# Ring chunks of 2 MB in 8 slots in place of 1 MB in 16: a weight-streaming decoder layer on eight cores

## Chip, cores and metric

One Trainium2 chip, all 8 cores. Each core runs the same program on its own 64 tokens of the 512 and reads all the weights for itself; there is no exchange between cores. The time is device microseconds of the slowest core. The profile is of one execution, and its rows are of the slowest core (core 5) where no other is named.

## What is computed

One layer of a decoder with three parallel branches and a SwiGLU block, all in 32-bit floats (BATCH 1, SEQ 512, D_MODEL 1024, D_FF 2816):

```python
h = rms_norm(x, pre_mix_g)
q, k, v, u_pool, u_conv, g_logits = split(h @ w_in)
attn = moba_attention(q, k, v, rel_bias) @ w_attn_o      # block-sparse, causal, relative bias
pool = pool_mixer(u_pool, w_pool_g, pool_scale) @ w_pool_o
conv = conv_module(u_conv, ...) @ w_conv_o               # GLU, depthwise 31, LayerNorm, swish
gates = sigmoid(g_logits + b_gate)
x = x + rms_norm((gates0*attn + gates1*pool + gates2*conv) @ w_out, post_mix_g)
gt, up = split(rms_norm(x, pre_ffn_g) @ w_ffn_in)
x = x + rms_norm((silu(gt) * up) @ w_ffn_out, post_ffn_g)
```

With 512 keys and blocks of 256, the attention sees every earlier key.

## The kernel before

The program is written engine by engine, with semaphores by hand. K and V are computed for all 512 tokens, everything else for the core's own 64 (conv and pool for 96, with a halo).

SyncE (SP) issues the large transfers, all on one queue, in one order. First x and w_k in five groups, then w_v in two; these fill x_raw and kv_raw. Then the list STREAM, the weights of everything else in the order of use: q, conv, pool, gate_pool, gate_conv, gate_attn, branch, out, then gate and up of the three feed-forward units ff0 to ff2, then down. An entry (name, kk, width) is one transfer: kk tiles of 128 rows of a weight, side by side, so that each of the 128 partitions gets one row of kk x width floats. Transfer c goes into slot c % SLOTS of the ring, 16 slots of 8 KB per partition, 1 MB per slot. The end of the list is finer: nine "down" of 1 MB, three "down_end" of half an MB, two "down_cut" of a quarter. Before issuing, SP waits:

```python
if c >= SLOTS:
    sp.wait_ge(chunk_used, c - SLOTS + 1)
elif c >= SLOT_K:
    sp.wait_ge(kv_step, 4 * (c - SLOT_K + 1))
```

The last four slots of the ring lie on kv_raw, the 16 tiles of the K and V weights; kv_step counts the tiles that the K and V matmuls have used. chunk_used counts the ring chunks that PE has used.

PE (TensorE) computes K (L707), V (L722), then takes the ring's chunks in order: chunk(c) waits until the transfer has landed in full (ring_full of its slot), halves issues two matmuls for one tile (the two halves of the output columns, L672), and the chunk's last matmul adds one to chunk_used. near_unit (L758) does conv and pool. Between them stand the transposes, the scores (L791), the attention (L821) and small sums. After the feed-forward units, down(u, pairs) multiplies ffT by the w_ffn_out chunks into bank 6, and down_last takes the finer chunks at the end. After that a sum of squares (ACT L494, PE L884), a power on POOL (L357) and two scalings on DVE (L664), and the output goes out in two halves (L276).

ACT, DVE and POOL convert what PE leaves in PSUM: scaling, softmax, taps of the convolution, norms, gates. Three smaller kinds of transfers run beside the stream: the bias rows (ACT queue, L399), the gate rows (POOL queue, L323), which DVE spreads over the partitions (L540) before it copies qT (L547), and the gain rows for the last norm, which SP issues ahead of the last 1-MB "down".

Of the kernel before, what the change touches and what calls it, by code (L numbers as in the profile page):

```python
# [28 lines left out]
D_MODEL = 1024  # L29
# [4 lines left out]
KT = D_MODEL // P  # L34
HALF = D_MODEL // 2
# [27 lines left out]

STREAM = ([("q", 4, 512)] * 2 + [("conv", 4, 512)] * 2 + [("pool", 8, 256)] +
          [("gate_pool", 2, 1024)] * 4 + [("gate_conv", 2, 1024)] * 4 + [("gate_attn", 2, 1024)] * 4 +
          [("branch", 2, 1024)] * 4 + [("out", 2, 1024)] * 4 +
          [(f"ff{u}_{part}", 2, 2 * n) for u, (_, n) in enumerate(FF_UNITS) for part in ("gate", "up") for _ in range(4)] +
          [("down", 2, 1024)] * 9 + [("down_end", 1, 1024)] * 3 + [("down_cut", 1, 512)] * 2)
FIRST, AFTER = {}, {}
# [15 lines left out]

SLOTS = 16
SLOT_K = SLOTS - 4


def build(nc, x_keys, w_k, w_v, stream, pad_in, gate_rows_in, gain_rows_in, vecs, pool_share, rel_bias, onehot_in, w_pool_g, out):  # L90
    base = 16512

    def at(name, kb_offset, shape, dtype=F32, rows=P):
        return nc.alloc_sbuf_tensor_at(name, [rows] + shape, dtype, offset=base + int(kb_offset * 1024))


    ring = at("ring", 0, [SLOTS, 2048])
    kv_raw = at("kv_raw", 8 * SLOT_K, [16, 512])

    A = 8 * SLOTS  # L100
    x_raw = at("x_raw", A, [KT, SEQ])
# [73 lines left out]
    with ExitStack() as ctx:  # L175
# [45 lines left out]
        d_made, pool_y_full, poolT_made = sem("d_made"), sem("pool_y_full"), sem("poolT_made")  # L221

        mix_made, mix_turned, mixT_made = sem("mix_made"), sem("mix_turned"), sem("mixT_made")
        ssq_made, ssq_full, ms_late_made, rs_late_made = (
# [20 lines left out]
        @block.sync  # L245
        def _(sp):
            for g, (k0, k1) in enumerate(K_GROUPS):
                def rows(src):
                    return bass.AP(src.tensor, src.offset + k0 * P * SEQ, [[(k1 - k0) * SEQ, P], [1, (k1 - k0) * SEQ]])

                sp.dma_start(x_raw[:, k0:k1, :], rows(x_keys)).then_inc(x_full[g], 16)
                sp.dma_start(kv_raw[:, k0:k1, :], rows(w_k)).then_inc(wk_full[g], 16)
            for j in range(2):
                sp.dma_start(kv_raw[:, 8 + 4 * j:12 + 4 * j, :], w_v[j]).then_inc(wv_full[j], 16)
            seen = {}
            for c, (name, kk, width) in enumerate(STREAM):
                i = seen[name] = seen.get(name, -1) + 1
                slot = c % SLOTS
                if c >= SLOTS:

                    sp.wait_ge(chunk_used, c - SLOTS + 1)
                elif c >= SLOT_K:

                    sp.wait_ge(kv_step, 4 * (c - SLOT_K + 1))
                if c == FIRST["down_end"] - 1:

                    sp.wait_ge(gain_ffn_zero, 1)
                    sp.dma_start(gain_ffn[0:P:16, 0:384], gain_rows_in[:, 1, 0:384]).then_inc(gain_ffn_full, 16)
                    sp.dma_start(gain_ffn[0:P:32, 384:480], gain_rows_in[0:8:2, 1, 384:480]).then_inc(gain_ffn_full, 16)
                    for r in range(2):  # L270
                        sp.dma_start(gain_ffn[32 * r:P:64, 480:HALF], gain_rows_in[2 * r:8:4, 1, 480:HALF]).then_inc(gain_ffn_full, 16)
                sp.dma_start(ring[:, slot, 0:kk * width], stream[name][i]).then_inc(ring_full[slot], 16)

            for cols in CUT:
                sp.wait_ge(out_ready, cols.stop // CUT[0].stop)
                sp.dma_start(out[:, cols], x1[:, cols]).then_inc(out_stored, 16)  # L276
            sp.wait_ge(out_stored, 16 * len(CUT))
# [219 lines left out]
        def _(dve):  # L497
# [108 lines left out]
            dve.wait_ge(gate_made, 3)  # L606
            dve.wait_ge(chunk_used, FIRST["branch"] + 1)
            dve.wait_ge(prob_turned, PAIRS)
            dve.scalar_tensor_tensor(mix_a[:, :], gate[:, 1, :], 1.0, bank[1][:, :], ALU.add, ALU.mult).then_inc(dve_step, 1)
            steps += 1  # L610
            dve.wait_ge(chunk_used, FIRST["branch"] + 2)
            link(dve.scalar_tensor_tensor(mix_b[:, :], gate[:, 2, :], 1.0, bank[2][:, :], ALU.add, ALU.mult))
# [55 lines left out]
        def _(pe):  # L668
# [172 lines left out]
            for k in range(KT):  # L841
                if k % 2 == 0:
                    w = chunk(c + k // 2)
                if k == 4:
                    pe.wait_ge(conv_diag_made, 1)
                    pe.matmul(bank[0][:, 320:320 + OWN], ones[0:OWN, :], diag[0:OWN, 0, 0:OWN], start=True, stop=True)\
                        .then_inc(conv_row_full, 1)
                ins = halves(bank[3], HALF, own[k], w[:, k % 2, :], k == 0, k == KT - 1)
                if k % 2:
                    ins.then_inc(chunk_used, 1)  # L850

            b0 = FIRST["branch"]

            def branch(c, dst, lhsTs, first, last):
                w = chunk(c)
                for i in range(2):
                    ins = halves(dst, HALF, lhsTs[i], w[:, i, :], first and i == 0, last and i == 1)
                ins.then_inc(chunk_used, 1)
                return ins

            pe.wait_ge(gate_summed, 2)
            branch(b0, bank[1], [poolT[:, c, :] for c in range(2)], True, True)
            pe.wait_ge(convT_made, 1)
            branch(b0 + 1, bank[2], [convT[:, c, :] for c in range(2)], True, True)
            pe.wait_ge(attnT_made, 2)
            branch(b0 + 2, bank[4], [attnT[:, p, :] for p in (0, 1)], True, False)
            branch(b0 + 3, bank[4], [attnT[:, p, :] for p in (2, 3)], False, True)

# [42 lines left out]

            def down(u, pairs):
                pe.wait_ge(ffT_made, u + 1)
                for j in range(pairs):
                    w = chunk(FIRST["down"] + 4 * u + j)
                    for h in range(2):
                        ins = halves(bank[6], HALF, ffT[:, u, j, h, :], w[:, h, :], (u, j, h) == (0, 0, 0), False)
                    ins.then_inc(chunk_used, 1)

            def down_last():  # L920

                u = len(FF_UNITS) - 1
                for i, (j, h) in enumerate([(1, 0), (1, 1), (2, 0)]):
                    w = chunk(FIRST["down_end"] + i)
                    halves(bank[6], HALF, ffT[:, u, j, h, :], w[:, 0, :], False, False).then_inc(chunk_used, 1)
                for i, cols in enumerate(CUT):
                    w = chunk(FIRST["down_cut"] + i)
                    halves(bank[6][:, cols], HALF // 2, ffT[:, u, 2, 1, :], w[:, 0, :], False, i == 1).then_inc(chunk_used, 1)
# [5 lines left out]
            turn_ff(1)  # L934
            down(0, 4)
            turn_ff(2)
            down(1, 4)
            down(2, 1)
            down_last()
# [122 lines left out]
```

## Time and profile before

| what | value |
|---|---|
| median of 2 runs | 216.16 us (215.81 to 216.5) |
| the profiled execution | 215.47 us |
| its span, slowest core (cores 211.5 to 213.7) | 213.7 us |
| PE busy | 188.2 us, 88% |
| DVE, ACT, POOL busy | 21%, 19%, 17% |
| read from HBM by the core | 67.37 MB, 317 GB/s over the span |
| share of the SP queue (q1) of the 16 DMA engines' time | 92.2% |

The execution's own time is 1.8 us longer than the span; this lies around the first and the last instruction. A busy share is an average over stages that have different limits, so the rows further below go by stage. PE is TensorE's matmuls, PEld its weight loads, SPq the issuing of SyncE. PEclk is the granted clock of TensorE as a share of 2.4 GHz. The DMA share is the mean busy share of the core's 16 DMA engines.

### The profile page before, as it was taken

What the parts mean: (1) busy time and instruction counts of PE and PEld (TensorE: products, weight loads), DVE (VectorE), ACT (ScalarE), POOL (GpSimd) and SP (SyncE); (2) the same over time, 40 slices, a digit from 0 to 9 for tenths busy, and PEclk for the clock granted to TensorE, in tenths of its full rate; (3) what the DMA queues carried; (4) which work ended last, traced back from release to release, by engine and by line L of the source; (5) the groups of instructions that cost most, each with busy time, mean ns of one, the idle gap of its engine ahead of it and who ended that gap; (6) DMA issues with size and microseconds to landing.
All of it is one profiled execution on the core that took longest, in us unless ns stands there. A gap on an engine that the chain in (4) does not pass through costs nothing.

```text
span 213.7 us, 2042 instructions; the slowest of 8 cores (211.5 to 213.7 us)
## 1 busy us (share of the span) xinstructions
PE 188.2 (88%) x809; PEld 75.4 (35%) x809; DVE 44.5 (21%) x102; ACT 40.9 (19%) x81; POOL 35.5 (17%) x54
## 2 busy tenths in 40 slices
PE   8999999999999999999997959999996576586590
PEld 3344444444445363536332313333332122021120
DVE  0132000025400068962045040011110101001003
ACT  3446705301006065322210020000110101000001
POOL 7655400010006009842000010100000000000001
PEclk9999999999999999999999996999999999999997
DMA  6999999999999999999999999999999999999801
GB/s 144 294 308 338 356 342 342 350 350 322 376 341 356 307 360 336 351 330 340 341 344 344 348 339 350 322 334 329 351 352 329 340 353 344 330 344 341 303 35 49
DMA packets 12662, 68.17 MB, mean 319 GB/s; under 512 B 2051, under 2 KB 3052, under 8 KB 5996
## 3 DMA queue, kind: packets, MB, share of 16 engines
q1 hardware_dynamic: 11120, 67.39, 92.2%
q10 hardware_dynamic: 1020, 0.54, 1.1%
q0 software_dynamic: 512, 0.11, 0.4%
q8 instruction: 6, 0.10, 0.3%
q14 instruction: 4, 0.03, 0.1%
HBM read 67.37 MB, written 0.26 MB: 317 GB/s over the span
## 4 chain that ended last, share of the span: by engine, by line
PE 61%; issue 34%; DVE 2%; POOL 1%; ACT 1%; POOLq 0%; DVEq 0%
PE bank L672 22%; PE bank L722 13%; PE bank L707 13%; PE bank L758 5%; PE bank L699 2%; PE bank L821 1%; PE bank L800 1%; PE bank L791 1%; PE bank L743 0%; PE bank L875 0%; DVE mix_a L617 0%; PE bank L735 0%; DVE mix_b L616 0%; ACT junk L466 0%; POOLq L175 0%
## 5 line engine op out<-in xcount | busy, mean ns | idle before, releaser
L672 PE MATMUL bank<-ring,xT 128*64 128x512 f32 (+1 forms) x192 | 41.7, 581 | 5.6 <-DMA ring<-in_ff_up_dram 3.7
L672 PE MATMUL bank<-ring,ffT 128*64 128x512 f32 (+1 forms) x92 | 21.2, 585 | 10.0 <-DMA ring<-in_down_dram 9.8
L722 PE MATMUL bank<-kv_raw,x_raw 128*128 128x512 f32 x64 | 28.2, 594 | 0.0
L707 PE MATMUL bank<-x_raw,kv_raw 128*128 128x512 f32 x64 | 27.9, 594 | 0.0
L672 PE MATMUL bank<-ring,h_own 128*64 128x512 f32 (+1 forms) x128 | 25.2, 542 | 0.0
L672 PEld LDWEIGHTS bank<-ring,xT 128*64 128x64 f32 x192 | 13.9, 140 | 31.4 <-issue 21.0
L707 PEld LDWEIGHTS bank<-x_raw,kv_raw 128*128 128x128 f32 x64 | 12.1, 190 | 15.8 <-issue 15.8
L722 PEld LDWEIGHTS bank<-kv_raw,x_raw 128*128 128x128 f32 x64 | 12.0, 190 | 14.5 <-issue 14.3
L672 PEld LDWEIGHTS bank<-ring,ffT 128*64 128x64 f32 x92 | 5.8, 135 | 24.5 <-DMA ring<-in_down_dram 11.6
L672 PEld LDWEIGHTS bank<-ring,h_own 128*64 128x64 f32 x128 | 9.1, 137 | 13.8 <-issue 12.7
L373 ACT ACTIVATE kv_raw<-kv_raw,vec 128x512 f32<-128x512 f32 x16 | 10.9, 721 | 9.5 <-DMA kv_raw<-in_w_k_dram 8.8
L357 POOL TENSOR_TENSOR stat<-stat 128x1 f32<-128x1 f32 x1 | 0.6, 567 | 71.1 <-DVE stat L622 71.1
L758 PE MATMUL bank<-ring,h_own 128*96 128x512 f32 (+1 forms) x32 | 10.7, 488 | 0.0
L315 POOL TENSOR_TENSOR ss<-ss,sq 128x512 f32<-128x512 f32 x6 | 7.6, 1270 | 5.0 <-ACT sq L382 4.6
L477 ACT ACTIVATE ff_tanh<-bank,stat 128x512 f32<-128x512 f32 (+1 forms) x3 | 2.0, 653 | 29.4 <-PE bank L672 19.0
L483 ACT ACTIVATE ffT<-bank 128x512 f32<-128x512 f32 (+1 forms) x3 | 1.7, 562 | 28.5 <-PE bank L908 28.5
L672 PE MATMUL bank<-ring,mixT 128*64 128x512 f32 x32 | 7.1, 595 | 0.0
L512 DVE COPY h_own<-x_raw 128x96 f32<-128x96 f32 x8 | 3.8, 490 | 14.7 <-DMA x_raw<-in_x_keys_dram 14.7
L758 PEld LDWEIGHTS bank<-ring,h_own 128*96 128x96 f32 x32 | 5.1, 163 | 4.8 <-issue 4.1
L699 PE MATMUL bank<-ones 128*128 128x512 f32 x6 | 5.3, 1053 | 1.0 <-DVE ones L507 1.0
L243 POOL TENSOR_TENSOR taps<-u_conv,vec 128x1984 f32<-128x1984 f32 x1 | 4.1, 4112 | 12.1 <-DVE u_conv L556 12.1
L519 DVE TENSOR_REDUCE stat<-bank 128x4 f32<-128x512 f32 x1 | 0.7, 691 | 25.4 <-PE bank L730 25.4
(155 smaller groups left out, 137.8 us busy)
## 6 DMA issues: line engine op xcount, KB each, us to landing
ring<-in_down_dram SPq DMA_DIRECT2D x9, 1024.0 KB, 29.7
ring<-in_ff_gate_dram SPq DMA_DIRECT2D x8, 1024.0 KB, 21.7
ring<-in_ff_up_dram SPq DMA_DIRECT2D x8, 1024.0 KB, 24.8
ring<-in_gate_pool_dram SPq DMA_DIRECT2D x4, 1024.0 KB, 32.6
ring<-in_gate_conv_dram SPq DMA_DIRECT2D x4, 1024.0 KB, 34.5
ring<-in_gate_attn_dram SPq DMA_DIRECT2D x4, 1024.0 KB, 19.1
ring<-in_branch_dram SPq DMA_DIRECT2D x4, 1024.0 KB, 14.1
ring<-in_out_dram SPq DMA_DIRECT2D x4, 1024.0 KB, 14.7
```

The lines of the kernel that those rows point to most:

```text
L243: return engine.tensor_tensor(taps[c][:, :, :], windows, w, ALU.mult)
L315: pool.tensor_tensor(ss[:, :], ss[:, :], sq[:, k, :], ALU.add).then_inc(sq_added, 1)
L373: act.activation(kv_raw[:, i, :], kv_raw[:, i, :], ACT.Copy, scale=vec[:, k:k + 1]).then_inc(w_scaled, 1)
L512: dve.tensor_copy(h_own[:, k, :], x_raw[:, k, NEAR_TOK - 1::-1]).then_inc(near_kept, 1)
L672: ins = pe.matmul(dst[64 * h:64 * h + 64, 0:n], lhsT, w[:, h * n:(h + 1) * n], start=start, stop=stop)
L699: pe.matmul(bank[7][:, :], ones[:, :], ones[:, :].unsqueeze(1).broadcast_to([P, 4, P]), start=True, stop=True)
L707: ins = pe.matmul(bank[p][:, :], kv_raw[:, k, p * P:(p + 1) * P], x_raw[:, k, :], start=k == 0, stop=k == KT - 1)
L722: ins = pe.matmul(bank[4 + t][:, :], x_raw[:, k, toks], kv_raw[:, KT + k, :], start=k == 0, stop=k == KT - 1)
L758: ins = pe.matmul(dst[0:NEAR_TOK, 0:n], near[k], w[:, i, :], start=k == 0, stop=k == KT - 1)
L791: ins = pe.matmul(bank[4 + 2 * g + odd][64 * half:64 * half + 64, :], qT[r, QT_PLACE[p], :], kT[r, p, :], start=True, stop=True)
L800: ins = pe.transpose(bank[4 + p][:, k * P:(k + 1) * P], prob[:, p, k * P:(k + 1) * P], ident[:, :])
L821: ins = pe.matmul(bank[ATTN_BANK[i]][64 * odd:64 * odd + 64, p * OWN:(p + 1) * OWN], v_tok[:, k, head * HEAD:(head + 1) * HEAD], probT[:, ...
```

## The change

Two neighbouring 1-MB transfers become one of 2 MB, with rows of 16 KB per partition; the 768-KB ones of ff2 become 1.5 MB with rows of 12 KB. "pool" stays at 1 MB. Of the nine 1-MB "down", eight become four and the ninth is a list entry of its own, down_mid; down_end and down_cut stay. By the list, 35 transfers are left of 63. The ring has 8 slots of 16 KB per partition, the same bytes; two slots lie on kv_raw, and wait for 8 and 16 tiles of it. The bytes and the matmuls are the same, and so is their order. A chunk counts as used after four tiles (eight for q and conv). The first branch chunk now holds both the pool and the conv projection, so a new semaphore, branch_made, tells DVE that the pool half is done.

```diff
-STREAM = ([("q", 4, 512)] * 2 + [("conv", 4, 512)] * 2 + [("pool", 8, 256)] +
-          [("gate_pool", 2, 1024)] * 4 + [("gate_conv", 2, 1024)] * 4 + [("gate_attn", 2, 1024)] * 4 +
-          [("branch", 2, 1024)] * 4 + [("out", 2, 1024)] * 4 +
-          [(f"ff{u}_{part}", 2, 2 * n) for u, (_, n) in enumerate(FF_UNITS) for part in ("gate", "up") for _ in range(4)] +
-          [("down", 2, 1024)] * 9 + [("down_end", 1, 1024)] * 3 + [("down_cut", 1, 512)] * 2)
+STREAM = ([("q", 8, 512), ("conv", 8, 512), ("pool", 8, 256)] +
+          [("gate_pool", 4, 1024)] * 2 + [("gate_conv", 4, 1024)] * 2 + [("gate_attn", 4, 1024)] * 2 +
+          [("branch", 4, 1024)] * 2 + [("out", 4, 1024)] * 2 +
+          [(f"ff{u}_{part}", 4, 2 * n) for u, (_, n) in enumerate(FF_UNITS) for part in ("gate", "up") for _ in range(2)] +
+          [("down", 4, 1024)] * 4 + [("down_mid", 2, 1024)] + [("down_end", 1, 1024)] * 3 + [("down_cut", 1, 512)] * 2)
...
-SLOTS = 16
-SLOT_K = SLOTS - 4
+SLOTS = 8
+SLOT_K = SLOTS - 2
...
-    ring = at("ring", 0, [SLOTS, 2048])
-    kv_raw = at("kv_raw", 8 * SLOT_K, [16, 512])
-
-    A = 8 * SLOTS
+    ring = at("ring", 0, [SLOTS, 4096])
+    kv_raw = at("kv_raw", 16 * SLOT_K, [16, 512])
+
+    A = 16 * SLOTS
...
-                    sp.wait_ge(kv_step, 4 * (c - SLOT_K + 1))
+                    sp.wait_ge(kv_step, 8 * (c - SLOT_K + 1))
...
-            dve.wait_ge(chunk_used, FIRST["branch"] + 1)
+            dve.wait_ge(branch_made, 1)
...
-            dve.wait_ge(chunk_used, FIRST["branch"] + 2)
+            dve.wait_ge(chunk_used, FIRST["branch"] + 1)
...
-                if k % 2 == 0:
-                    w = chunk(c + k // 2)
+                if k % 4 == 0:
+                    w = chunk(c + k // 4)
...
-            def branch(c, dst, lhsTs, first, last):
-                w = chunk(c)
-                for i in range(2):
-                    ins = halves(dst, HALF, lhsTs[i], w[:, i, :], first and i == 0, last and i == 1)
-                ins.then_inc(chunk_used, 1)
-                return ins
+            def branch(w, dst, lhsTs, made):
+                for i, lhsT in enumerate(lhsTs):
+                    ins = halves(dst, HALF, lhsT, w[:, i, :], i == 0, i == len(lhsTs) - 1)
+                ins.then_inc(made, 1)
...
-            def down(u, pairs):
+            def down(u):
                 pe.wait_ge(ffT_made, u + 1)
-                for j in range(pairs):
-                    w = chunk(FIRST["down"] + 4 * u + j)
-                    for h in range(2):
-                        ins = halves(bank[6], HALF, ffT[:, u, j, h, :], w[:, h, :], (u, j, h) == (0, 0, 0), False)
+                for g in range(2):
+                    w = chunk(FIRST["down"] + 2 * u + g)
+                    for i in range(4):
+                        j, h = 2 * g + i // 2, i % 2
+                        ins = halves(bank[6], HALF, ffT[:, u, j, h, :], w[:, i, :], (u, j, h) == (0, 0, 0), False)
                     ins.then_inc(chunk_used, 1)
 
             def down_last():
 
                 u = len(FF_UNITS) - 1
+                pe.wait_ge(ffT_made, u + 1)
+                w = chunk(FIRST["down_mid"])
+                for h in range(2):
+                    ins = halves(bank[6], HALF, ffT[:, u, 0, h, :], w[:, h, :], False, False)
+                ins.then_inc(chunk_used, 1)
```

The weights are laid out to match on the host, so each transfer reads one contiguous piece of HBM, before and after.

## Rows read from the trace of the kernel before

**Rows 1.** The page's first line.

```profile
span 213.7 us, 2042 instructions; the slowest of 8 cores (211.5 to 213.7 us)
```

**Rows 2.** PE's waits on DMA: who, for what: us in total, times, longest.

```profile
PE bank L672 <- DMA ring<-in_down_dram: 9.8, 9, 1.6
PE bank L672 <- DMA ring<-in_ff_up_dram: 3.7, 4, 1.5
```

**Rows 3.** Stretches: length, PE, PEld, DVE, ACT, POOL busy, PEclk, DMA share, GB/s.

```profile
26.00:64.00 38.00, 38.00 (x106) 17.12 (x104) 6.88 (x21) 5.10 (x9) 1.05 (x1) 1.00 1.00 347
...
156.00:170.00 14.00, 10.17 (x54) 3.27 (x50) 1.30 (x2) 1.18 (x2) 0.00 (x0) 1.00 0.99 337
170.00:200.00 30.00, 20.17 (x93) 6.20 (x95) 1.33 (x3) 1.09 (x2) 0.00 (x0) 1.00 1.00 343
200.00:203.00 3.00, 1.44 (x10) 0.33 (x8) 0.00 (x0) 0.00 (x0) 0.00 (x0) 1.00 0.77 272
203.00:208.00 5.00, 4.83 (x28) 1.47 (x24) 0.00 (x0) 0.00 (x0) 0.00 (x0) 1.00 0.09 36
```

**Rows 4.** Timeline of PE: start, us, line, operation, count, [idle before and releaser].

```profile
158.61 1.51 PE L672 MATMUL bank<-ring,xT 128*64 128x384 f32 x8
...
198.99 1.94 PE L672 MATMUL bank<-ring,ffT 128*64 128x512 f32 x8 [0.82 <-DMA ring<-in_down_dram]
202.49 3.70 PE L672 MATMUL bank<-ring,ffT 128*64 128x512 f32 x16 [1.56 <-DMA ring<-in_down_dram]
206.36 1.96 PE L672 MATMUL bank<-ring,ffT 128*64 128x512 f32 x12 [0.17 <-DMA ring<-in_down_end_dram]
```

**Rows 5.** SP's DMA queue, packets, MB, share: 110:150, 157:168, 205.12:205.72, 207.00:207.25.

```profile
q1 hardware_dynamic: 1854, 13.48, 99.2%
...
q1 hardware_dynamic: 683, 3.72, 98.9%
...
q1 hardware_dynamic: 4, 0.02, 6.6%
...
q1 hardware_dynamic: 3, 0.01, 6.3%
```

**Rows 6.** Timelines of PE on core 0, core 7 and core 1, in this order.

```profile
171.66 1.59 PE L672 MATMUL bank<-ring,xT 128*64 128x384 f32 x8 [2.00 <-DMA ring<-in_ff_up_dram]
...
183.33 2.62 PE L672 MATMUL bank<-ring,ffT 128*64 128x512 f32 x8 [2.12 <-DMA ring<-in_down_dram]
...
180.09 1.94 PE L672 MATMUL bank<-ring,ffT 128*64 128x512 f32 x8 [2.15 <-DMA ring<-in_down_dram]
```

**Rows 7.** Stretches behind these idles, core 0, 7 and 1, columns as in rows 3.

```profile
173.00:176.40 3.40, 3.13 (x11) 0.89 (x10) 0.00 (x0) 0.00 (x0) 0.00 (x0) 0.50 0.98 352
...
184.50:188.00 3.50, 3.05 (x8) 0.53 (x6) 0.00 (x0) 0.00 (x0) 0.00 (x0) 0.52 0.99 335
...
180.00:184.00 4.00, 3.24 (x14) 0.97 (x16) 0.00 (x0) 0.00 (x0) 0.00 (x0) 1.00 0.97 352
```

**Rows 8.** Timeline of SP's issues: start, us until issued, count.

```profile
32.15 0.44 SPq L272 DMA_DIRECT2D ring<-in_gate_conv_dram  x1
...
64.53 2.22 SPq L272 DMA_DIRECT2D ring<-in_gate_attn_dram  x2
68.15 0.33 SPq L272 DMA_DIRECT2D ring<-in_branch_dram  x1
```

**Rows 9.** DMA issues: count, KB each, median us to landing (first row: the issue at 32.15).

```profile
ring<-in_gate_conv_dram SPq DMA_DIRECT2D x1, 1024.0 KB, 35.0
...
bias<-near_sb ACTq DMA_DIRECT2D x8, 48.0 KB, 10.9
...
gate<-in_gate_rows_dram POOLq DMA_DIRECT2D x4, 6.0 KB, 6.3
```

**Rows 10.** Timelines of DVE (first row) and PE before the scores.

```profile
75.71 0.01 DVE L540 LOAD_MASK_SELECT gate<-gate  x1 [19.01 <-DMA gate<-in_gate_rows_dram]
...
79.60 1.95 PE L791 MATMUL bank<-kT,qT 64*64 64x512 f32 x16
```

More of the change, by code:

```diff
@@ L221, in build @@
         d_made, pool_y_full, poolT_made = sem("d_made"), sem("pool_y_full"), sem("poolT_made")
+        branch_made = sem("branch_made")
         mix_made, mix_turned, mixT_made = sem("mix_made"), sem("mix_turned"), sem("mixT_made")
@@ L847, in _ @@
                         .then_inc(conv_row_full, 1)
-                ins = halves(bank[3], HALF, own[k], w[:, k % 2, :], k == 0, k == KT - 1)
-                if k % 2:
+                ins = halves(bank[3], HALF, own[k], w[:, k % 4, :], k == 0, k == KT - 1)
+                if k % 4 == 3:
                     ins.then_inc(chunk_used, 1)
             b0 = FIRST["branch"]
-            def branch(c, dst, lhsTs, first, last):
-                w = chunk(c)
-                for i in range(2):
-                    ins = halves(dst, HALF, lhsTs[i], w[:, i, :], first and i == 0, last and i == 1)
-                ins.then_inc(chunk_used, 1)
-                return ins
+            def branch(w, dst, lhsTs, made):
+                for i, lhsT in enumerate(lhsTs):
+                    ins = halves(dst, HALF, lhsT, w[:, i, :], i == 0, i == len(lhsTs) - 1)
+                ins.then_inc(made, 1)
             pe.wait_ge(gate_summed, 2)
-            branch(b0, bank[1], [poolT[:, c, :] for c in range(2)], True, True)
+            w = chunk(b0)
+            branch(w[:, 0:2, :], bank[1], [poolT[:, c, :] for c in range(2)], branch_made)
             pe.wait_ge(convT_made, 1)
-            branch(b0 + 1, bank[2], [convT[:, c, :] for c in range(2)], True, True)
+            branch(w[:, 2:4, :], bank[2], [convT[:, c, :] for c in range(2)], chunk_used)
             pe.wait_ge(attnT_made, 2)
-            branch(b0 + 2, bank[4], [attnT[:, p, :] for p in (0, 1)], True, False)
-            branch(b0 + 3, bank[4], [attnT[:, p, :] for p in (2, 3)], False, True)
+            branch(chunk(b0 + 1), bank[4], [attnT[:, p, :] for p in range(PAIRS)], chunk_used)
             def turn_cut(banks, src, made, turned):
@@ L934, in _ @@
             turn_ff(1)
-            down(0, 4)
+            down(0)
             turn_ff(2)
-            down(1, 4)
-            down(2, 1)
+            down(1)
             down_last()
@@ L1005 @@
         "w_v": chunks(w_in[:, 2 * ATT:3 * ATT], plain, 4).reshape(2, P, 4, ATT),
-        "q": chunks(w_in[:, 0:ATT], plain, 4),
-        "conv": chunks(w_in[:, COL_CONV:COL_GATE], plain, 4),
+        "q": chunks(w_in[:, 0:ATT], plain, 8),
+        "conv": chunks(w_in[:, COL_CONV:COL_GATE], plain, 8),
         "pool": chunks(w_in[:, COL_POOL:COL_CONV], plain, 8),
-        "branch": chunks(np.concatenate([a["w_pool_o"][0], a["w_conv_o"][0], a["w_attn_o"][0]], axis=0), plain, 2),
-        "out": chunks(a["w_out"][0], TURNED, 2),
+        "branch": chunks(np.concatenate([a["w_pool_o"][0], a["w_conv_o"][0], a["w_attn_o"][0]], axis=0), plain, 4),
+        "out": chunks(a["w_out"][0], TURNED, 4),
         "vecs": np.concatenate(
@@ L1019 @@
     for i, name in enumerate(("gate_attn", "gate_pool", "gate_conv")):
-        feeds[name] = chunks(w_in[:, COL_GATE + i * D_MODEL:COL_GATE + (i + 1) * D_MODEL], plain, 2)
+        feeds[name] = chunks(w_in[:, COL_GATE + i * D_MODEL:COL_GATE + (i + 1) * D_MODEL], plain, 4)
     down_order = []
@@ L1023 @@
         for part, off in (("gate", 0), ("up", DFF)):
-            feeds[f"ff{u}_{part}"] = chunks(a["w_ffn_in"][0][:, off + b:off + b + 2 * n], TURNED, 2)
+            feeds[f"ff{u}_{part}"] = chunks(a["w_ffn_in"][0][:, off + b:off + b + 2 * n], TURNED, 4)
         down_order += [(b + h * n) // P + j for j in range(n // P) for h in range(2)]
-    feeds["down"] = chunks(a["w_ffn_out"][0], down_order[:-4], 2)
+    feeds["down"] = chunks(a["w_ffn_out"][0], down_order[:16], 4)
+    feeds["down_mid"] = chunks(a["w_ffn_out"][0], down_order[16:18], 2)
     feeds["down_end"] = chunks(a["w_ffn_out"][0], down_order[-4:-1], 1)
```

## The prediction

> **What bounds the kernel now.** I read the page first, then PE's waits, its timeline, and the stretches. The page [rows 1] gives a span of 213.7 us on core 5. PE is busy most of it, and this misleads. PE's waits [rows 2] for data are in one place: 9.8 + 3.7 = 13.5 us for ring transfers of the "down" and "ff_up" weights. In the timeline [rows 4] the row at 158.61 us, the first chunk of ff2, is the last one without a wait: up to there PE sets its own pace with the weights already in the ring, and from there it waits for nearly each chunk. The stretches [rows 3], of the five that cover 26 to 200 us the two with the highest and the lowest rate and the last, show the other side: the DMA engines are busy 0.99 to 1.00 of the time at 337 to 347 GB/s, in every stage, whatever PE does. So the stream is one unbroken run, and the program ends a fixed time after it: the last matmul of "down" is done at 206.36 + 1.96 = 208.32 us, the span is 213.7, so 5.4 us of norms and output that the change doesn't touch. One more thing is to be seen in [rows 3]: from 200 to 203 us the share is 0.77, from 203 to 208 only 0.09, that is 1.4 engines of 16. The last 5 us belong to one late engine; a transfer lands when its last row is there, so that engine's own work sets the end.
>
> It follows how the parts are to be costed: what PE or the small transfers lose before 158 us is hidden by the 13.5 us that PE waits later, and only two things count: the time the stream takes, and what PE has left when it ends.
>
> **Part by part.**
>
> *Fewer, longer rows.* I count 63 transfers in the old list and 35 in the new. Each of the 28 that go had 128 rows, 8 for each of 16 engines. What a row costs beside its bytes can be read where one engine is alone [rows 5]: 4-KB rows from 205.12 us take 6.6% x 16 x 0.60 us / 4 = 158 ns each, 2-KB rows from 207.00 us 6.3% x 16 x 0.25 us / 3 = 84 ns. Twice the bytes cost 74 ns more, so 10 ns are the row's own. That makes 28 x 8 x 10 ns = 2.2 us per engine, with a completion packet each (at no more than 10 ns) 2.5 us: the most that can be gained if the engine is the limit. The other end comes from rows under load: 8-KB rows from 110 to 150 us cost 99.2% x 16 x 40 us / 13.48 MB = 47.1 ns per KB (386 ns each), 6-KB rows from 157 to 168 us 98.9% x 16 x 11 us / 3.72 MB = 46.8. Alone, an 8-KB row would cost 84 + 3 x 74 = 306 ns, 37.4 per KB. So a fifth of the time under load is waiting for something else, which can hide the row's own cost: 10 ns apiece should make the shorter rows dearer by 0.4 ns per KB, and they are 0.3 cheaper. So the gain may be nothing. Read as a trend, the 0.3 of 47.1 is a loss of 0.6% for a third more bytes in a row, 1.5% for twice the bytes, and of the 181 us from 26 to 207 in which the ring's transfers run 2.7 us. Ends -2.5 and +2.7. I take -1.2, half of the gain, because the 10 ns is measured cleanly and the 0.3 ns lies within the spread of the stages.
>
> *Coarser landings at the end.* PE can start a chunk when all of it is there. Today the second MB of the last pair of "down" is multiplied from 198.99 us [rows 4], the first before that; after the change both start at 198.99. Behind them stand down_mid (a 1-MB chunk, as today), three half MB and two cuts, unchanged. By the rows: 3.70 us for the 16 matmuls of the pair, 3.70 for the 16 of the mid chunk and the first two end chunks, 1.96 for the rest: 198.99 + 3.70 + 3.70 + 1.96 = 208.35 us, against 208.32 today. So the finer tail of the list just absorbs it: +0.0 us on this core, with no slack left.
>
> *The clock.* With 2 MB per landing, one lands each 2.097 / 0.343 = 6.1 us (the rate of 170 to 200 us, [rows 3]) and PE works 3.70 of them, so it idles 2.4 us at a time. Before, idles of 2 us and more in this stretch occur three times on the eight cores [rows 6]: 2.00 us on core 0, 2.12 on core 7, 2.15 on core 1. Behind the first two the granted clock went to half (1.2 GHz) some 1.2 us into the next chunk [rows 7], at 0.50 for 3.40 us on core 0 and at 0.52 over 3.50 on core 7; on core 1 it stayed at full speed. Between chunks this is free. Behind the last landing it isn't: 3.4 us at half speed do 1.7 us of work, and nothing is left to absorb the other 1.7. Bounds 0 and +1.7. I take +1.2: idles longer than any of these recur on every core and the slowest of eight counts, but part of a low stretch may fall in the idle itself. The Trainium skill, in "TensorE: Matmul & The Clock Gate", section "HAM oscillation — how this bites in real kernels", describes the same pattern: a kernel whose matmuls per tile are shorter than its wait for the next tile starts every tile at the low clock. By that rule the full 1.7 would be due; two of the three idles here agree, core 1 doesn't.
>
> *Slots.* Eight slots of 2 MB hold what sixteen of 1 MB held, but a slot comes free only when all of it is used, and the 1 MB of "pool" takes a whole one. Today two MB of "gate_attn" are on their way behind "gate_conv" before K and V are done; after, slot 7 waits for kv_step 16, so what follows "gate_conv" is issued only at 64.53 us [rows 8]. "gate_conv" lands at 32.15 + 35.0 = 67.2 us [rows 8, 9], so the late engine goes on without a gap, 2.7 us ahead; engines up to 5 us ahead of it (the tail of [rows 3]) run dry for 5 - 2.7 = 2.3 us, with 0.4 of issue 2.7. The next issue comes at 68.15, when q is used, against data that last at 3.1 us per MB until 73.4, and later ones are in time likewise. Cost 0, since the late engine sets the end; at worst, if the dry time of the early ones counted in full, +2.7.
>
> *Edits with one answer.* The semaphore branch_made stands in for one count of chunk_used behind the same matmul, and PE takes the same matmuls in the same order: nothing. A pair of "ff1" may land up to one MB, 3 us, later than PE wants its first half; the 13.5 us hide that. SP issues the loads of gain_ffn ahead of down_mid, as before of the ninth "down"; DVE needs them only for the last norm.
>
> *Small transfers in the same engines.* The gate rows of the POOL queue hold DVE until 75.71 us; three shuffles and the copy of qT follow, and the scores start at 79.60 [rows 10]. The gate rows take 6.3 us to land, the bias rows of the ACT queue 10.9 [rows 9]. If each waits behind rows twice as long, at worst they take twice as long, up to 10.9 us later. Less than the 13.5 us again; without that cover it would cost that much.
>
> **Sum.** Profiled execution 215.47 us (span 213.7 and 1.8 around it): -1.2 for rows, +0.0 for the tail, +1.2 for the clock, 0 for slots: 215.5. The median of the runs shown lies 0.7 above that execution, so 216.2.
>
> **Rivals.**
> - All of the row cost is gained, and the clock holds: 216.2 - 2.5 = 213.7. For it: the engines are never idle. Against: 6-KB rows are no dearer than 8-KB rows.
> - The clock falls behind the last landing on the slowest core, and rows gain nothing: 216.2 + 1.7 = 217.9, slower than before. It decides once PE idles over about 2 us ahead of the last pair. For it two of three idles, against it core 1.
> - The ring runs dry at 64.5 us and the loss stays: 216.2 + 2.7 = 218.9. Against it: most engines end 5 us early.
> - Long rows are in each other's way: +2.7 and the clock's 1.2, 220.1 or more. Only the 0.3 ns speaks for it.
> - The waiting is per row, not per byte. An 8-KB row waits 386 - 306 = 80 ns; with half as many rows 40 of each 386 go, 10%; on 54 of the ring's 58 MB, of 181 us, that is 17 us: 199. Against it: a 6-KB row would then cost 232 + 80 = 312 ns, 50.8 per KB, and it costs 46.8. The Trainium skill, in "SBUF — State Buffer", section "The DMA setup-cost knee", says that larger transfers move faster, 341 GB/s at 1 MiB and 395 at 4 MiB; by that rule 2 MiB lies near 370, an estimate, and the stream is some 8% shorter. The share of 0.99 in [rows 3] leaves no pause between transfers that larger ones could save.
>
> **How the numbers follow.** My forecast has 0.55, the rivals in their order 0.15, 0.13, 0.06, 0.05 and 0.06. Without the last three (0.17) the cases reach from 213.7 to 217.9; with half a microsecond for what one run differs from the next, 213.2 to 218.4. About 2% is what a measurement of this kernel can tell from no change: below 211.8 lies the last rival and little else, 0.07; above 220.5 part of the fourth and what I don't see, 0.06; between them 0.87.
>
> **What would show it.** Right: a DMA share of 0.99 at 337 to 347 GB/s in the same stretches; PE's waits for "down" in half as many pieces of about 2.4 us; a granted clock of 0.50 in several stretches behind 160 us on most cores; the last matmul within 208.3 + 1.7 and - 2.5 us. A DMA share under 0.9 between 64 and 70 us would be the dry ring. Wrong: a rate in the long stretches that changes by over 1.5%, either way, or a PE with over 2 us of work when the last cut has landed.

## The result, and the profile after

The change costs 3.9 us: 219.63 us (median of 11 runs, 218.67 to 228.47) against 215.78 (10 runs), ratio 1.0179 [1.0153, 1.0206]. All ratios leave out slow executions, in which some cores ran at a lower clock and the time was several per cent longer, such as the one of 228.47 us. The forecast of 216.2 was too low, and the time lies above its range. The profiled execution took 219.63 us, its span is 217.8, 4.1 more than in [rows 1].

The cores of the kernel after, with span and mean granted clock:

```profile
core 4: 214.0 us, clock 0.984
core 5: 216.8 us, clock 0.966
core 6: 217.8 us, clock 0.877
core 7: 217.8 us, clock 0.873
```

All cores are longer, and two more so, at a lower clock. Where the first part comes from, the page shows at a glance: what the DMA engines moved in each of 40 slices.

```profile
GB/s 145 275 318 366 351 337 337 361 334 344 375 217 334 302 309 343 326 343 367 338 325 358 340 349 343 352 346 340 328 346 361 327 347 355 340 319 336 217 18 48
```

The twelfth slice (59.9 to 65.3 us) has 217 GB/s. The stretches of the same core (6) answer to [rows 3], columns as there:

```profile
62.00:64.00 2.00, 2.00 (x6) 0.76 (x4) 0.00 (x0) 0.00 (x0) 0.00 (x0) 1.00 0.78 210
64.00:66.00 2.00, 2.00 (x17) 1.06 (x16) 0.00 (x0) 1.46 (x3) 1.38 (x1) 1.00 0.76 143
66.00:68.00 2.00, 2.00 (x20) 1.15 (x16) 0.00 (x0) 1.45 (x3) 1.76 (x4) 1.00 0.83 265
...
70.00:85.00 15.00, 13.43 (x62) 6.37 (x62) 6.18 (x19) 5.27 (x13) 2.43 (x1) 1.00 0.99 324
85.00:110.00 25.00, 25.00 (x168) 11.77 (x164) 13.02 (x19) 5.46 (x14) 10.76 (x15) 0.82 1.00 340
110.00:156.00 46.00, 42.18 (x153) 13.68 (x154) 8.92 (x21) 4.57 (x11) 1.51 (x4) 0.77 1.00 345
156.00:196.00 40.00, 40.00 (x174) 13.94 (x172) 3.35 (x5) 2.46 (x4) 0.00 (x0) 0.81 1.00 340
...
203.00:206.00 3.00, 3.00 (x14) 0.90 (x12) 0.00 (x0) 0.00 (x0) 0.00 (x0) 0.81 0.55 193
206.00:208.00 2.00, 2.00 (x10) 0.65 (x8) 0.00 (x0) 0.00 (x0) 0.00 (x0) 0.81 0.20 81
```

From 62 to 68 us the share is 0.76 to 0.83 and the rate 143 to 265 GB/s. From 70 to 85 us the share is 0.99 again, but the rate only 324: the engines are busy, and their rows take longer. From 85 us on it is as in the kernel before. Over the eight cores' rows 62 to 70 us has 241 GB/s (188 to 280) where before has 344 (341 to 348), 70 to 85 us 316 for 338; from 85 us on no stretch differs by more than 4 GB/s. So 8 us x 103 + 15 us x 22 GB/s = 1.15 MB are missing per core, 3.4 us at 340 GB/s; 0.8 MB of it in the dry stretch, 0.3 in the slower rows behind it. The last ring transfer lands at 209.2 us on the mean of the cores, for 206.8: 2.4 us later. SP's issues (answering to [rows 8]; lines are one further down than before) show why:

```profile
12.27 22.61 SPq L273 DMA_DIRECT2D ring<-in_gate_conv_dram  x2
64.54 3.94 SPq L273 DMA_DIRECT2D ring<-in_gate_attn_dram  x2
75.18 4.00 SPq L273 DMA_DIRECT2D ring<-in_branch_dram  x2
```

Nothing is issued between the second gate_conv (34.6 us) and 64.54, the last K and V tile; then 2 MB at a time. The last gate_conv lands on the fastest engine at 62.1 to 62.8 us, on the middle one near 64, on the slowest at 66.3 to 67.3: by 64.5 half of the engines have nothing left.

The second part is the tail, and the clock. PE behind 199 us on core 1, core 4 and core 6 (as in [rows 4]):

```profile
200.97 10.46 PE L673 MATMUL bank<-ring,ffT 128*64 128x512 f32 x44 [2.56 <-DMA ring<-in_down_dram]
...
199.45 9.34 PE L673 MATMUL bank<-ring,ffT 128*64 128x512 f32 x44 [0.67 <-DMA ring<-in_down_dram]
...
199.76 12.78 PE L673 MATMUL bank<-ring,ffT 128*64 128x512 f32 x52
```

Core 4 ends its matmuls 0.69 us behind the last landing, as before (0.7). Core 1 idles 2.56 us and then has half the clock (1.2 GHz):

```profile
201.00:204.40 3.40, 3.40 (x10) 0.98 (x12) 0.00 (x0) 0.00 (x0) 0.00 (x0) 0.51 1.01 365
```

Its last matmul ends 1.73 us behind the last landing. On cores 6 and 7 PE doesn't wait for weights again: at a clock of about 0.81 from 86 us on it is the bound. In the kernel before PE is busy 25.0 + 42.1 us from 85 to 156; at 0.81 that is 82.9, 15.7 more, and [rows 2] have 13.5 to spare. On core 6 it ends 3.4 us behind the last landing of 209.1, on core 7 3.3 behind 209.3, which makes these two the slowest.

The third thing is at 79 us, as [rows 10], DVE and PE of core 0:

```profile
79.59 0.01 DVE L541 LOAD_MASK_SELECT gate<-gate  x1 [23.32 <-DMA gate<-in_gate_rows_dram]
...
81.92 1.57 PE L792 MATMUL bank<-kT,qT 64*64 64x512 f32 x12 [2.67 <-DVE qT L548]
```

The gate rows are 3.9 us later than in [rows 10], and PE waits; on the eight cores 1.1 to 2.7 us. The bias rows take 12.1 to 12.9 us to land on the eight cores, for 10.9 to 11.8. PE's waits at the end come in the pieces that were forecast, core 5:

```profile
PE bank L673 <- DMA ring<-in_down_dram: 8.2, 4, 2.7
```

### The profile page after: what moved, and what is told of

It reads as the page before. It is cut to its first block, busy times and chain, and to the rows that moved or that the text cites. A ratio compares the mean times of both kernels' runs of the same rounds, so it can differ in the third digit from the quotient of the medians.

```text
span 217.8 us, 2013 instructions; the slowest of 8 cores (214.0 to 217.8 us)
## 1 busy us (share of the span) xinstructions
PE 206.5 (95%) x809; PEld 82.3 (38%) x809; DVE 44.5 (20%) x102; ACT 41.0 (19%) x81; POOL 35.4 (16%) x54
## 4 chain that ended last, share of the span: by engine, by line
PE 58%; issue 30%; DMA 5%; DVE 3%; POOL 2%; ACT 0%; POOLq 0%; DVEq 0%
PE bank L673 24%; PE bank L723 13%; PE bank L708 13%; DMA gate<-in_gate_rows_dram 5%; PE bank L700 2%; PE bank L822 1%; PE bank L801 1%; DVE gate L541 1%; PE bank L792 1%; POOL gate L324 1%; POOL gate L322 1%; PE bank L744 0%; PE bank L874 0%; DVE mix_a L618 0%; PE bank L736 0%
## 5 line engine op out<-in xcount | busy, mean ns | idle before, releaser
L673 PE MATMUL bank<-ring,xT 128*64 128x512 f32 (+1 forms) x192 | 48.2, 672 | 0.2 <-DVE xT L639 0.2
L673 PE MATMUL bank<-ring,h_own 128*64 128x512 f32 (+1 forms) x128 | 29.1, 610 | 0.0
L673 PEld LDWEIGHTS bank<-ring,xT 128*64 128x64 f32 x192 | 16.2, 160 | 29.8 <-issue 29.8
L673 PE MATMUL bank<-ring,ffT 128*64 128x512 f32 (+1 forms) x92 | 23.6, 678 | 0.0
L708 PEld LDWEIGHTS bank<-x_raw,kv_raw 128*128 128x128 f32 x64 | 12.2, 192 | 15.7 <-issue 15.4
L673 PEld LDWEIGHTS bank<-ring,h_own 128*64 128x64 f32 x128 | 10.0, 148 | 16.2 <-issue 15.0
L673 PEld LDWEIGHTS bank<-ring,ffT 128*64 128x64 f32 x92 | 7.3, 156 | 15.1 <-issue 14.9
L374 ACT ACTIVATE kv_raw<-kv_raw,vec 128x512 f32<-128x512 f32 x16 | 10.9, 719 | 8.8 <-DMA kv_raw<-in_w_k_dram 8.3
L673 PE MATMUL bank<-ring,mixT 128*64 128x512 f32 x32 | 9.9, 792 | 0.0
L513 DVE COPY h_own<-x_raw 128x96 f32<-128x96 f32 x8 | 3.2, 414 | 15.0 <-DMA x_raw<-in_x_keys_dram 15.0
```

What stands on the lines that cost most here:

```text
L374: act.activation(kv_raw[:, i, :], kv_raw[:, i, :], ACT.Copy, scale=vec[:, k:k + 1]).then_inc(w_scaled, 1)
L513: dve.tensor_copy(h_own[:, k, :], x_raw[:, k, NEAR_TOK - 1::-1]).then_inc(near_kept, 1)
L673: ins = pe.matmul(dst[64 * h:64 * h + 64, 0:n], lhsT, w[:, h * n:(h + 1) * n], start=start, stop=stop)
L708: ins = pe.matmul(bank[p][:, :], kv_raw[:, k, p * P:(p + 1) * P], x_raw[:, k, :], start=k == 0, stop=k == KT - 1)
```

## Experiments

Theory: the refill in units of 2 MB leaves the engines dry at 62 to 70 us, and what isn't moved then is missing at the end. Rivals: long rows cost by themselves; the late small transfers make PE late; the clock and the coarse landings do it in the tail. Four chips were used, one for each group (E1 to E4, E5 to E8, E9 to E12, E13 to E16). Ratios are to runs of the kernel before on the same chip, and those of different groups aren't compared to a tenth of a per cent. Rates in GB/s and landings are means over the eight cores of the profile.

**E1. The rows of before at the issue times of after.** Before's list and landings; each pair is issued when the kernel after would issue its 2 MB.

```diff
+PAIRED = [2, 2, 1] + [2] * 26 + [1] * 6
+LATE = []
+for _g, _n in enumerate(PAIRED):
+    _kv = {6: 8, 7: 16}.get(_g, 0)
+    LATE += [(_kv, sum(PAIRED[:_g - 7]) if _g >= 8 else 0)] * _n
...
+                    sp.wait_ge(kv_step, LATE[c][0])
...
+                    sp.wait_ge(chunk_used, LATE[c][1])
```

> The kernel before, with its 1-MB transfers and 16 slots, but each transfer is issued only when the changed kernel would issue the one that holds it (pairs wait for the same counts; the second two MB of gate_attn for K and V to end, and so on). Rows, landings and matmuls stay as before. Theory 'dry ring' (the changed kernel is slower because its engines stand idle from 62 to 68 us and that time never comes back): a DMA share well under 0.9 between 64 and 68 us, last landing of down_cut at about 209 us in place of 207, time 2 to 2.5 us above before, some 218. Theory 'clock in the tail' (2-MB landings let PE's clock fall): last landing may move, but the last matmul stays 0.7 us behind it, so this kernel keeps only what the stream loses. Theory 'long rows' (16-KB rows move slower): same time as before, 215.8.

Measured: 1.0045 [1.0015, 1.0075]; 62 to 70 us at 263 GB/s, 70 to 85 at 304. The dry stretch is there with 8-KB rows. On this chip the kernel before took 220.35 us, with a mean clock of about 0.905 on two to eight of its cores in every run, so the stream probably sets less of the time here than elsewhere. The kernel after itself wasn't run on this chip.

**E2. The first MB of gate_attn early.** After, with the transfer of the last slot in two halves, at kv_step 12 and 16.

```diff
-                    sp.wait_ge(kv_step, 8 * (c - SLOT_K + 1))
+                    sp.wait_ge(kv_step, 8 if c == SLOT_K else 12)
...
+                if c == SLOTS - 1:
...
+                    sp.wait_ge(kv_step, 16)
...
```

> The changed kernel, with only the transfer in the last slot (the first 2 MB of gate_attn) issued as two halves, the first when 12 of the 16 K and V tiles are used (48.7 us) and the second when all are. Theory 'dry ring': DMA share back at 0.97 or more between 62 and 68 us, last landing near 207 us, time 2 to 2.5 us under the changed kernel's 219.6, some 217.3. Theories 'clock in the tail' and 'long rows': no gain, 219.6.

Measured: 1.0071 [1.0035, 1.0108]; 289 GB/s at 62 to 70, 330 at 70 to 85. The dip is about halved, not gone: 16 MB ahead have become 15, since pool takes a slot of 2 MB.

**E3. The gate rows early.** After, with their issue ahead of the wait for kv_step 16.

```diff
-            pool.wait_ge(kv_step, 2 * KT)
             link(pool.memset(gate[:, :, :], 0.0))
             ...
+            pool.wait_ge(kv_step, 2 * KT)
```

> The changed kernel, with the four gate-row transfers of the POOL queue issued at 47 us, ahead of the wait for K and V, in place of behind it. DVE then spreads them long before qT, and PE no longer waits 1.4 to 2.7 us for qT at 79 us. Theory 'stall trips the clock' (this idle of PE on all cores at once is what lets the granted clock of a pair of cores go to 0.81 from 86 us on): no core with a mean clock under 0.95, time 0.5 to 1 us less, some 218.8. Theory 'dry ring': the stream ends where it ended, 209 us; the 0.81 clock may or may not stay, and time is within 0.5 us of 219.6.

Measured: 1.02 [1.0119, 1.0281], the slowest of the group, with 250 GB/s at 62 to 70 us. PE's wait for qT at 79 us is gone on all cores; core 5 of the profile has another one there, 5.5 us for pool_tok. What the earlier gate rows are worth can't be told, as the kernel after wasn't run beside it.

**E4. Down in halves.** After, with the four 2-MB transfers of down as two each, with a semaphore of its own for the second.

> The changed kernel, with each of the four 2-MB transfers of 'down' issued as two halves with a semaphore each, so that PE can start on the first MB; slots and refills unchanged. Theory 'clock in the tail': PE's idles in 'down' fall from 2.0-2.6 us to under 2, the last matmul stands 0.7 us behind the last landing on every core whose clock isn't at 0.81 (1.0 to 2.3 us on cores 1 and 5 of the changed kernel), time 0.5 to 1.2 us less, some 218.7. Theory 'dry ring': last landing at 209 us as in the changed kernel, time within 0.5 us of 219.6.

Measured: 1.0115 [1.004, 1.0191]; the last matmul is 0.69 to 0.72 us behind the last landing on seven cores, 267 GB/s at 62 to 70 us. So that part of the tail is understood, and a loss of about 1% is there without it. What the tail itself costs doesn't follow, as the kernel after is missing beside it.

**E5. The kernel after, on a second chip.**

> The changed kernel unchanged, on the chip of the three kernels beside it, so that each is compared with it there. All theories: 1.5 to 2% over before; DMA share under 0.9 from 62 to 68 us; last landing 2 to 2.5 us behind that of before on average over the cores.

Measured: 221.43 us for 215.39, 1.0261 [1.021, 1.0312]; in each of the three runs used six cores have a mean clock below 0.95, the lowest 0.87. Of the kernel before, three of six runs had one such pair, at 0.92.

**E6. Rows of 8 KB.** After, but each 2-MB transfer as two contiguous ones of 1 MB into the halves of the slot, with one count.

> The changed kernel with its slots, refills and landings, but each transfer of 1.5 or 2 MB issued as two of half the size, one behind the other, into the halves of the slot, with rows as long as before; one semaphore counts both, so PE still starts on a chunk when all of it is there. The row length alone goes back. Theory 'long rows' (16-KB rows move slower): the time goes back towards before, by over 1%. Theory 'dry ring and coarse landings': the time stays within 0.5% of the changed kernel, the stretch from 62 to 68 us is as dry, and rates outside it are equal. Theory 'small transfers wait behind long rows': the landing of the bias rows goes back from 12-15 us to 11, and PE's idle for them at 79 us goes with it, 2 us or more on the cores that have it; the time gains at most 0.5%.

Measured: 1.0146 [1.0117, 1.0176]; 232 GB/s at 62 to 70 us, no idle of PE at 79, no core below a mean clock of 0.95. The dry stretch is as deep as in E5, and the time 1.1% less. E5 differs in the length of the rows, and also in the clock. E15 and E16 below have long rows without such a price, so it seems to go with the clock; why the clock kept up here with short rows wasn't tested further.

**E7. E2 and E4 together.**

> The changed kernel with two repairs together: the transfer in the last slot issued in two halves (the first at 12 of 16 K and V tiles) and the 'down' transfers in halves with a semaphore each. Theory 'dry ring and coarse landings': both losses go, the ratio to before falls from about 1.018 to 1.000 to 1.005, the last matmul 0.7 us behind the last landing on all cores at full clock. Theory 'long rows': at most half of the loss goes, ratio 1.01 or more.

Measured: 1.0153 [1.0124, 1.0183]; every core ends 0.70 to 0.74 us behind its last landing, 62 to 70 us has 261 GB/s. Of the 2.6% of E5, 1.5 stay although the tail is repaired on every core and the dip is smaller; the last landing is at 209.0 us, for 206.6 in E8. So what stays is in the stream. The half repair was worth less than was expected.

**E8. The kernel before, for its trace on that chip.**

> The kernel before unchanged, one look, so that its stretches, landings and granted clocks on this chip stand beside those of the three others. All theories: no stretch of DMA share under 0.9 before the stream ends, last matmul 0.7 us behind the last landing.

Measured: 214.93 us. Core 5, as a measure for what follows:

```profile
64.00:66.00 2.00, 2.00 (x16) 1.03 (x16) 0.00 (x0) 1.35 (x3) 1.32 (x1) 1.00 1.06 335
62.00:70.00 8.00, 8.00 (x44) 3.83 (x43) 0.00 (x0) 3.29 (x6) 3.37 (x5) 1.00 1.01 333
70.00:85.00 15.00, 14.86 (x69) 6.91 (x69) 7.84 (x19) 6.33 (x16) 4.61 (x2) 1.00 0.99 338
...
203.00:206.00 3.00, 3.00 (x16) 0.90 (x14) 0.00 (x0) 0.00 (x0) 0.00 (x0) 1.00 0.16 63
206.00:208.00 2.00, 1.88 (x12) 0.61 (x12) 0.00 (x0) 0.07 (x1) 0.00 (x0) 1.00 0.03 10
```

On the chip of E9 to E12 cores 6 and 7 had a mean clock of 0.85 to 0.86 in nearly all runs, of the kernel before too, which took 227.84 us. So these four are compared by the mean span of the cores with a mean clock above 0.95: before 213.19 us. This measure leaves out what a lower clock costs, and it is a mean, not the slowest core.

**E9. Long from ff0 on.** Before's sixteen slots and 1-MB transfers up to out; then neighbouring pairs as one transfer with 16-KB rows, except the two pairs that lie on both ends of the ring.

```diff
+PAIR = {}
+_c = FIRST["ff0_gate"]
+while _c + 1 < FIRST["down_end"] - 1:
+    if STREAM[_c][0] == STREAM[_c + 1][0]:
+        PAIR[_c] = _c % SLOTS < SLOTS - 1
+        _c += 1
+    _c += 1
...
+                last = c + 1 if PAIR.get(c) else c
+                if last >= SLOTS:
...
+                    sp.wait_ge(chunk_used, last - SLOTS + 1 + bool(short))
```

> The kernel before, with its sixteen slots and its 1-MB transfers up to the weights of out; from ff0 on the transfers are the 2-MB (ff2: 1.5-MB) ones of the change, except two pairs that lie on both ends of the ring. If the loss comes from the ring that runs dry at 62 to 85 us and from small transfers that are late at 79 us, there is none of it here: 62 to 70 us at about 343 GB/s, no idle of PE at 79 us, the last landing within 0.5 us of that of before, and only the tail left (0.7 to 2.3 us from last landing to last matmul): ratio 0.998 to 1.007. If long rows cost by themselves wherever they run, most of the loss stays: 1.010 to 1.020.

Measured: 213.26, 0.07 us more. Long rows and coarse landings from ff0 on cost nothing on these cores.

**E10. Before, with late gate rows.**

```diff
-            pool.wait_ge(kv_step, 2 * KT)
+            pool.wait_ge(chunk_used, 2)
             link(pool.memset(gate[:, :, :], 0.0))
```

> The kernel before, with the gate rows issued when q is used (68.2 us) in place of after the last K and V tile (64.6 us): 3.6 us later, against 1.6 us that qT has in hand there, so PE should idle about 2 us at 79 to 80 us as in the kernel after, with the stream untouched. If idle time of PE before 158 us is hidden, as the prediction had it: ratio 0.998 to 1.002, last landing as before. If such an idle is what sends the clock of pairs of cores to about 0.81 from 86 to 91 us on, with PE out of slack afterwards: 0.81 in several profiles or runs and a ratio of 1.005 to 1.015.

Measured: 213.37, 0.18 more; PE waits 0.69 to 1.21 us for qT on cores 0 to 5, less than I expected. Such an idle is hidden. Cores 0 to 5 of the profile keep a mean clock of 0.98 and more. But in 3 of the 8 runs a pair of these cores was below 0.95, in 2 of 11 of the kernel before. So whether the idle has a part in the lower clock stays open.

**E11. E6 and E7 together.**

> The kernel after with three repairs at once: 8-KB rows, the first MB of gate_attn issued at the twelfth K and V tile, and down landing in halves. If the three parts add up, what is left is the half of the dry stretch that the early MB doesn't repair (last landing 1.0 to 1.8 us later than before): ratio 1.004 to 1.009, below both runs with a part of the repairs (1.0146 with 8-KB rows alone, 1.0153 with the other two). If the dry ring alone sets the time, the rows change nothing on top of the early MB: 1.012 to 1.018.

Measured: 213.97, 0.78 more (0.4%); 330 GB/s at 62 to 70 us. Little dip, little loss. But E7 waits for the same counts before each issue and has, with 16-KB rows and on another chip, 261 GB/s; why its dip is deeper wasn't tested.

**E12. E9 from the start of the list**, so all long rows and coarse landings, with 1-MB slots.

> The 2-MB transfers of the change with the ring kept in sixteen 1-MB places, so pool wastes none, and 2 MB of gate_attn are on their way before the last K and V tile, as before; a pair that would lie on both ends of the ring goes as two halves. If the grain of the slots is the main cause, 62 to 70 us come back to over 325 GB/s and the last landing to within 0.8 us of before; what is left are the late small transfers at 79 us (PE idle 1.5 to 2.5 us) and the tail: ratio 1.003 to 1.010. If long rows cost by themselves, it is as slow as the kernel after: 1.018 or more. If only the dry ring counted: 0.998 to 1.003.

Measured: 213.74, 0.55 more; 341 GB/s at 62 to 70.

E13 to E16 put the four corners on one chip.

**E13. The kernel after again.**

> The kernel after, unchanged, as the corner with everything: ratio 1.018 to 1.026, 62 to 70 us at about 237 GB/s, last landing 2.4 to 3.0 us later than before.

Measured: 1.0107 [1.0012, 1.0201], less than expected, from three runs; 250 GB/s at 62 to 70, 312 at 70 to 85; last landing at 209.8 us.

**E14. E1 again.**

> The rows and landings of before, the issue times of after. If the refill at 2 MB a time makes the loss by itself: ratio 1.010 to 1.016, last landing over 2 us later than before. If its loss is small as in the first run of this kernel (1.0045): 1.002 to 1.008, and the rest of the 2 to 2.6% belongs to what coarse landings do to the refills (a slot comes free a MB later, since PE starts a pair when all of it is there) and to the long rows.

Measured: 1.0105 [1.0064, 1.0145], all of it without a long row; last landing at 208.7. Core 5:

```profile
64.00:66.00 2.00, 2.00 (x18) 1.12 (x18) 0.00 (x0) 1.52 (x3) 1.38 (x1) 1.00 0.57 44
62.00:70.00 8.00, 8.00 (x43) 3.87 (x42) 0.00 (x0) 3.29 (x6) 3.37 (x5) 1.00 0.83 202
70.00:85.00 15.00, 14.86 (x70) 6.89 (x70) 8.01 (x19) 6.33 (x16) 4.78 (x2) 1.00 0.98 312
...
203.00:206.00 3.00, 2.50 (x12) 0.89 (x12) 0.00 (x0) 0.00 (x0) 0.00 (x0) 1.00 0.95 350
206.00:208.00 2.00, 1.34 (x6) 0.20 (x4) 0.00 (x0) 0.00 (x0) 0.00 (x0) 1.00 0.81 319
208.00:210.00 2.00, 1.85 (x14) 0.68 (x12) 0.00 (x0) 0.00 (x0) 0.00 (x0) 1.00 0.05 20
```

The last three rows, against the last two of E8 (on another chip), are the answer to the prediction. Before, most engines are done by 203 us and one goes on alone; here nearly all work until 208. The early engines have lost the lead that I had them waste, and the end has moved as well.

**E15. E12 again.**

> The rows and landings of after, the 1-MB refills of before. If the refill is the cause: 62 to 70 us at over 325 GB/s, ratio 1.001 to 1.007, as the undisturbed cores of its first run had it (0.55 us longer than those of before). If long rows or coarse landings cost by themselves: 1.010 or more.

Measured: 1.0019 [0.995, 1.0089]; last landing at 206.9. Core 5:

```profile
64.00:66.00 2.00, 2.00 (x16) 0.92 (x15) 0.00 (x0) 1.25 (x3) 1.22 (x1) 1.00 1.01 341
62.00:70.00 8.00, 8.00 (x43) 3.87 (x42) 0.00 (x0) 3.29 (x6) 3.37 (x5) 1.00 0.98 344
70.00:85.00 15.00, 14.10 (x65) 6.67 (x65) 6.96 (x19) 5.77 (x15) 3.42 (x1) 1.00 1.03 338
...
203.00:206.00 3.00, 3.00 (x16) 0.70 (x12) 0.00 (x0) 0.00 (x0) 0.00 (x0) 1.00 0.28 109
206.00:208.00 2.00, 1.89 (x14) 0.68 (x12) 0.00 (x0) 0.00 (x0) 0.00 (x0) 1.00 0.03 13
```

No dip, and the old tail. PE of core 6, in the same run:

```profile
81.30 0.39 PE L807 MATMUL bank<-ident,pool_tok 96*128 96x96 f32 x2 [2.48 <-ACT pool_tok L445]
```

The bias rows take 18.5 us to land on this core (17.0 to 18.5 on the eight) and hold PE for 2.48 us, and the core's span is 213.0: hidden.

**E16. E9 again.**

> The long rows and coarse landings of after from ff0 on, before that the kernel before: ratio 0.998 to 1.005 if what is left is the tail alone, 1.010 or more if long rows cost wherever they run.

Measured: 0.9997 [0.9948, 1.0046]; last landing at 206.7.

So on this chip the refills alone (1.0105) cost about what the whole change costs (1.0107), and the rest without them little (1.0019). The intervals of E13 and E15 are wide, with three runs each. By the mean span of the cores with a clock above 0.95, in the same runs, the whole change costs 2.9 us, the refills alone 2.0, the rows and landings without them 0.8 (E12 had 0.55) and those of the last half 0.2. So the refills are most of the loss, and up to a third may be the rest. No version beats the kernel before.

## Why the prediction was wrong, step by step

*What bounds the kernel*: right. The stream sets the end, and the idles of PE at 79 us were hidden (E10, E15), as long as PE keeps its clock.

*Slots*: this step failed. "Cost 0, since the late engine sets the end": the dry time, its place and its cause were foreseen, down to the first issue at 64.53 us, and it stood as a rival at 2.7 us with a chance of 0.06. It measures 1.0105, 2.3 us of 215.6 (1.4 to 3.1). I took the late engine for a server of its own that runs at its own speed and goes on without loss. The same text had the number against that: 386 ns for an 8-KB row under load, 306 alone, a fifth of it waiting for something else. The landings show where the late engine loses. This is when the last of the 16 engines was done, in us, mean of the eight cores:

| run | last gate_conv | last gate_attn | last down_cut |
|---|---|---|---|
| before | 66.9 | 79.4 | 206.8 |
| after | 66.8 | 83.6 | 209.2 |
| E14, refills alone | 66.6 | 81.0 | 208.7 |
| E15, all but the refills | 66.8 | 79.8 | 206.9 |

It is on time at the end of gate_conv, and 1.6 to 4.2 us late at the end of gate_attn. So it is delayed while the others start again, not at the end of the stream. In that stretch the engines are busy (0.98 to 0.99 from 70 to 85 us) and move 312 to 316 GB/s for 338, so each row takes longer. Why rows are slower there isn't shown. That the engines wait for each other at something they share is the likely reading, but what passes isn't a fixed 340 GB/s. The missing 1.15 MB are 3.4 us by the rate; 1.9 to 3.2 us reach the last landing (E14 and E13 against 206.6 and 206.8 in the two profiles of the kernel before). In E14 the rest comes back because the engines end closer together: the middle one is 3.9 us later than before, the last 1.9. The lead of the early engines wasn't slack.

*Rows, -1.2*: not there. E16 has long rows on the last half and gives 0 (-1.1 to +1.0 us); 110 to 156 us rose from 338 to 342 GB/s with E14's short rows as well, and the 341 of E16 brought no earlier landing. That the waiting under load hides the row's own cost fits; this step had weighed it and then counted half of the gain. The rivals of longer rows that hinder each other (+2.7) and of waiting per row (-17) fall too.

*Coarse landings, +0.0*: right; 0.7 us behind the last landing on the cores whose clock doesn't fall.

*The clock, +1.2*: right in kind and in size on a core (1.73 for 0.7 on core 1, E7 takes it away), but mostly not on the time. In E15 and E16 some cores have up to 2.4 us behind the last landing. They set the span there, but by little: 213.9 us against 213.8 for the slowest core without it in E15, 214.3 against 213.4 in E16, since these aren't the cores whose stream ends last. The 0.0019 of E15 is 0.4 us (-1.1 to +1.9). The pattern that this step likened it to, matmuls shorter than the wait for the next tile, isn't this one: 3.70 us of matmuls stood against 2.4 of wait. What I didn't foresee is a third level over long stretches (below). On cores 5 to 7 PE had 2.3 to 3.4 us left behind the last cut, one of the prediction's own signs of being wrong.

*Small transfers*: right. They came later (18.8 us for bias rows at most, on core 0 in E12; 10.9 before), by less than PE's later waits. The Trainium skill, in "DMA: Bandwidth & Descriptors", section "Queues, rings and completion order", says that each engine takes turns between its queues a whole packet at a time; the rows agree in direction: 10.5 to 11.3 us on the cores of E6 and E14 with 8-KB rows in the large queue, 12.1 to 18.5 on those of the kernel after and E15 with 16-KB rows.

*What is left open.* The whole change cost 1.0179 and 1.0261 on two chips, 1.0107 on the third. The difference goes with pairs of cores at a clock near 0.81: on the first chip the three runs without such a pair took 218.67, 218.72 and 219.73 us, the eight with one 218.82 to 220.44, median 219.64. That is 0.9 us between the medians of few runs. So of the 3.9 us there the stream's later end has 2.4, and the clock and the tail the rest; how it divides isn't shown. Why the clock falls so early in this kernel wasn't found.

## What to carry to other kernels

In a stream that keeps all DMA engines busy, don't take the lead of engines that end early for slack. Cost a dry stretch as missing bytes by the rate of the whole stream, which gave 3.4 us here for 1.9 to 3.2 measured, and look for it where the ring's refill stops (here 30 us without an issue). Slots of twice the size are not the same buffer: they come free later and waste what doesn't fill them, and two MB less in flight at the wrong moment cost more than 28 saved transfers gave. Larger transfers can be had without larger slots (E15), but gave nothing here.

## What the runs showed of the hardware that was not expected

Transfers of 2 MB with 16-KB rows run at the rate of 1 MB with 8-KB rows: 341 and 338 GB/s at 110 to 156 us (E15, before).

Pairs of cores (0 and 1, 2 and 3, and so on) go to a granted clock of about 0.81, between the two levels of 1.2 and 2.4 GHz, and stay there for long: cores 6 and 7 of the profile after from 86 us to the end, but for two stretches of 3.4 us at 0.50. By the mean clock it came in 8 of 11 runs of the kernel after on the first chip, in all three used on the second and in two of three of E13, and in none used of E6, E14 and E16. It isn't the change's alone: on the chip of E1 the kernel before had such cores in every run, and core 4 of E1's profile is at 0.81 from 122 us on. The Trainium skill, in "TensorE: Matmul & The Clock Gate", section "Seeing it yourself", describes a current limiter that takes a whole die to 13/16 (0.8125); the level agrees, but here it took pairs, with cores 4 and 5 of the same die at 0.984 and 0.966.
